# Both even-layer attentions of a half placed beside one down projection, in pairs of products; tensor-tensor masks; norm factors dealt out

## The chip, the cores and the metric

The kernel runs on the eight cores of one Trainium2 chip. Each core computes one of the eight sequences of the batch, alone, with no exchange between cores. The metric is the device time of the slowest core in microseconds (us).

## What is computed

Two decoder layers over a sequence of 2048 tokens and 1024 channels. The reference, cut to its stages:

```python
h = x
for i in range(2):
    h = h + 0.5 * swiglu(rms_norm(h, norm_ffn_a[i]), wg_a, wu_a, wd_a)       # 1024 -> 2816 -> 1024
    hn = rms_norm(h, norm_mix[i])
    mix = even_mixer(hn) if i == 0 else odd_mixer(hn)
    h = h + mix
    h = h + 0.5 * swiglu(rms_norm(h, norm_ffn_b[i]), wg_b, wu_b, wd_b)
    h = h + sigmoid(rms_norm(h, norm_ple[i]) @ ple_gate[i]) * (p[i] @ ple_proj[i])
return rms_norm(h, final_norm)

def even_mixer(h):   # two attentions on one projection
    out_a = dsa_attention(...)    # 8 query heads, one shared key and value head; an indexer's
                                  # scores pick the 256 best causal keys of each query
    ob = diff_attention(...)      # 4 heads: (softmax(q1 k1) - lam softmax(q2 k2)) v, causal, then a norm
    return concat(out_a, ob) @ w_out
```

`out_a` needs a search for each query's bound on the indexer's scores, which ends in a mask of 0 and 1, kept in DRAM (`mt_s`). `odd_mixer` is a mixture of dilated windows with 16 heads.

## The kernel before

**Tiling.** Channels lie on the 128 partitions, tokens on the free axis. The tokens are worked in two halves (h = 0, 1) of two chunks (a = 2h, b = 2h + 1) of 512. A product is one output block of 128 channels by 512 tokens. The order is one flat list of steps, written by `steps()`; each engine walks the same list and issues only its own part of each step, so the list sets the order on all engines. Where two strands are mixed, `spread` puts the groups of one evenly between the steps of the other (by the times of `MAIN_US`), and `weave` does so for the search of the bounds.

**Steps.** G is a gate and up product of a feed-forward (16 matmuls), D a part of a down product (22 matmuls in all, cut by `D_PARTS` into six parts of 3 and two of 2), O an output projection (8), P the gated embedding (10), J a quarter of a rotated projection (4), VB, VW and VO the value projections. SQ, NA, NF and NH are a norm: squares (ScalarE), their sum over channels (TensorE), the factor `rstd` (ScalarE) and, per NH, two blocks of `hn` (VectorE). `norm_end` is NA, NF and four NH.

**Attention.** A unit is one block of 128 keys. For the differential attention it is BE (two matmuls K·Q into banks 4 and 5, an exponential of up to 128x1024 by ScalarE into `eX`, on the diagonal a mask by VectorE) and, two units later, BV (four matmuls into banks 6, 7 and 3). For the top-k attention it is AE (two matmuls, exponential, and always a mask by `mt_of(i)`, line 1485) and AV (two matmuls into banks 6 and 7). BE and AE have one pair of score banks: the next unit's matmuls wait for the exponential of the last one. At the end of a run of units B1, B2, BQ, B3 (or AF, AG, AH) divide and store. For half 0 there are 48 units B and 36 units A, for half 1 there are 112 and 100. The two odd attentions (R in this text: steps RE, RV, UE, UV, 56 and 88 units) are built alike and run beside the down stages D(0,1,1) and D(1,1,0).

**Placement.** The differential attention of a half runs beside a down stage: D(0,0,1) for half 0 and D(1,0,0) for half 1. The top-k attention runs beside the next projections: `even_proj(1)` for half 0, `odd_proj(0)` for half 1. Its queries lie in `QA[h]`, at 100 KB for half 0 (inside `actt`, so it cannot be loaded before the down stage has ended) and at 146 KB for half 1; AH (line 1807) writes the result over the queries, and the output projection reads it there. The rotated projections write `t1`, `t2` (VectorE, line 1482), `stg` (GpSimd, line 1757) and store them to `fm_s` or `qk_s` (SyncE). MBL loads the differential result into `MB`, whose room is that of `stg`, after the last of these stores.

**Banks.** The main products take turns in the banks of RING: four, (0, 1, 2) beside even attentions and (0, 1) beside odd ones. NA takes one turn too.

Of the kernel before, what the change touches and what calls it, by code (L numbers as in the profile page):

```python
# [234 lines left out]

def diff_groups(h):
# [98 lines left out]
def parted(groups, last):  # L335

    groups = list(groups)
    n = 1 + max(k for k, g in enumerate(groups) if last in g)
    return groups[:n], groups[n:]


# [1731 lines left out]
```

## Time and profile before

| | us |
|---|---|
| median of 3 runs | 3472.32 |
| lowest, highest | 3469.13, 3472.49 |
| the profiled execution | 3469.57 |
| its span (slowest core, core 4) | 3468.0 |
| spans of the eight cores | 3445.2 to 3468.0 |
| TensorE busy | 3014.2 (87%) |
| VectorE, ScalarE, GpSimd busy | 1729.7, 1403.1, 875.8 |

Stages are told by their first and last TensorE instruction, in us from the span's start:

| stage | from | to | length |
|---|---|---|---|
| D(0,0,1) with attention B of half 0 | 592.9 | 720.5 | 127.6 |
| even_proj(1) with attention A of half 0 | 721.4 | 882.9 | 161.5 |
| wait, then wout(0,0) starts | 882.9 | 903.4 | 20.5 |
| D(1,0,0) with attention B of half 1 | 1450.1 | 1668.0 | 217.9 |
| odd_proj(0) with attention A of half 1 | 1668.1 | 1961.0 | 292.9 |
| even_proj(0), alone, to its last J | 270.4 | 362.7 | 92.3 |
| odd_proj(1), alone, to its last J | 2578.0 | 2669.6 | 91.6 |

An engine's busy time in a stretch is to be read against the length of the stretch, and "idle before" names who ended the waits. PEclk 1.00 is TensorE at 2.4 GHz; during the stretches at half of that it runs at 1.2 GHz.

### The profile page before, as it was taken

The numbers are of one execution on the slowest core, as the hardware profiler recorded it, in microseconds if no ns is written. First come the engines' busy times: TensorE is split into PE (matmuls) and PEld (weight loads), VectorE is DVE, ScalarE is ACT, GpSimd is POOL, SyncE is SP. The second block draws the span as 40 slices with busy tenths as digits, with TensorE's granted clock in tenths as the row PEclk, the third lists the DMA queues.
The fourth block names the chain that finished last, engine by engine and source line by source line (L and its number), as shares of the span: only waits on it lengthen the run. The fifth ranks groups of instructions, "written<-read, shape, count | busy, mean of one in ns | idle before, by whom it ended". The sixth has DMA issues, their size and how long they took to land.

```text
span 3468.0 us, 39704 instructions; the slowest of 8 cores (3445.2 to 3468.0 us)
## 1 busy us (share of the span) xinstructions
PE 3014.2 (87%) x14917; PEld 1286.1 (37%) x15216; DVE 1729.7 (50%) x2431; ACT 1403.1 (40%) x1874; POOL 875.8 (25%) x968
## 2 busy tenths in 40 slices
PE   7997698977699979999666899979998699988997
PEld 2443233322234434433221344534443244543442
DVE  2214597458589968522579622652114223655114
ACT  2111365643366646566444423742110214753113
POOL 0014332226212241111044300341026101233014
PEclk9999899999899999999888999989999899999998
DMA  7449434355433444422424453615367744556443
GB/s 133 77 74 212 90 72 86 72 147 143 87 61 65 70 58 84 100 58 62 116 71 97 94 109 77 140 34 98 70 113 193 161 83 88 158 132 131 76 64 76
DMA packets 165934, 341.01 MB, mean 98 GB/s; under 512 B 62576, under 2 KB 82800, under 8 KB 163696
## 3 DMA queue, kind: packets, MB, share of 16 engines
q0 software_dynamic: 55456, 190.41, 33.3%
q1 hardware_dynamic: 110288, 148.05, 13.5%
q8 instruction: 122, 2.00, 0.2%
q14 instruction: 68, 0.56, 0.1%
HBM read 465.88 MB, written 62.91 MB: 152 GB/s over the span
## 4 chain that ended last, share of the span: by engine, by line
PE 61%; DVE 15%; DMA 8%; ACT 7%; issue 5%; POOL 3%; SPq 1%; POOLq 0%; ACTq 0%; DVEq 0%
PE pp L1087 60%; DVE hn L1485 4%; DVE eX L1485 4%; DMA vO<-vs 2%; ACT eX L1332 2%; DVE t L1482 2%; DVE I L1485 2%; POOL stg L1757 1%; SPq L1826 1%; DMA fm_s<-stg 1%; DMA qk_s<-stg 1%; DVE mk L1490 1%; DMA vs<-vos 1%; DMA outT<-ot 1%; DVE act L1482 1%
## 5 line engine op out<-in xcount | busy, mean ns | idle before, releaser
L1087 PE MATMUL pp<-hn,w 128*128 128x512 bf16 x7071 | 1653.1, 388 | 124.5 <-DVE hn L1485 26.2
L1087 PEld LDWEIGHTS pp<-hn,w 128*128 128x128 bf16 x7232 | 699.2, 99 | 1023.9 <-issue 153.9
L1087 PE MATMUL pp<-act,w 128*128 128x512 bf16 x2712 | 653.0, 381 | 21.7 <-issue 9.9
L1482 DVE TENSOR_TENSOR act<-sg,pp 128x512 bf16<-128x512 f32 x352 | 240.4, 685 | 676.3 <-PE pp L1087 636.5
L1332 ACT ACTIVATE sg<-pp 128x512 f32<-128x512 f32 x416 | 247.3, 596 | 775.1 <-PE pp L1087 749.4
L1332 ACT ACTIVATE eX<-pp 128x1024 bf16<-128x1024 f32 (+3 forms) x296 | 282.4, 954 | 359.8 <-PE pp L1087 358.5
L1087 PEld LDWEIGHTS pp<-act,w 128*128 128x128 bf16 x2816 | 249.2, 98 | 319.8 <-issue 54.4
L1332 ACT ACTIVATE sq<-h 128x1024 bf16<-128x1024 f32 x144 | 151.1, 1055 | 454.3 <-DVE h L1485 236.8
L1757 POOL TENSOR_TENSOR stg<-t,t 128x512 bf16<-128x512 f32 x136 | 245.2, 1823 | 268.5 <-DVE t L1482 231.3
L1485 DVE SCALAR_TENSOR_TENSOR eX<-eX,mT 128x1024 bf16<-128x1024 bf16 x136 | 225.5, 1685 | 86.0 <-ACT eX L1332 65.3
L1485 DVE SCALAR_TENSOR_TENSOR hn<-h,gsb,rstd 128x512 bf16<-128x512 f32 x256 | 187.3, 800 | 99.3 <-ACT rstd L1332 99.2
L1744 POOL TENSOR_TENSOR sq<-sq,sq 128x1024 bf16<-128x1024 bf16 x68 | 150.3, 2211 | 236.9 <-ACT sq L1332 236.3
L1485 DVE SCALAR_TENSOR_TENSOR I<-rb,WI,I 128x512 f32<-128x512 f32 (+3 forms) x280 | 191.7, 685 | 23.2 <-ACT rb L1332 15.7
L1087 PE MATMUL pp<-eX,VA 128*128 128x512 bf16 x269 | 91.0, 422 | 119.2 <-DVE eX L1485 77.2
L1485 DVE SCALAR_TENSOR_TENSOR h<-pp,h 128x512 f32<-128x512 f32 x128 | 88.0, 688 | 212.7 <-PE pp L1087 211.8
L1482 DVE TENSOR_TENSOR t<-pp,rope 128x1024 f32<-128x1024 f32 x136 | 159.9, 1217 | 65.9 <-POOL stg L1757 44.1
L1332 ACT ACTIVATE eO<-pp 128x1024 bf16<-128x1024 f32 (+1 forms) x144 | 145.7, 1012 | 86.8 <-PE pp L1087 85.5
L1332 ACT ACTIVATE rb<-pp 128x1024 f32<-128x1024 f32 (+3 forms) x160 | 140.1, 892 | 98.9 <-PE pp L1087 74.7
L1332 ACT ACTIVATE mk<-I,bnd 128x512 bf16<-128x512 f32 (+6 forms) x105 | 142.5, 1357 | 28.4 <-POOL bnd L1791 22.0
L1490 DVE TENSOR_SCALAR_CACHE_REDUCE mk<-I,bnd 128x384 bf16<-128x384 f32 (+6 forms) x105 | 147.7, 1407 | 0.3
L1738 POOL DMA_DIRECT2D w<-ffn_b_wg x44 | 24.2, 549 | 356.2 <-PE pp L1087 340.8
L1764 POOL TENSOR_TENSOR h<-h,ptmp 128x512 f32<-128x512 f32 x64 | 87.8, 1378 | 95.3 <-DVE ptmp L1482 95.1
(109 smaller groups left out, 2378.7 us busy)
## 6 DMA issues: line engine op xcount, KB each, us to landing
w<-ffn_a_wg POOLq DMA_DIRECT2D x44, 512.0 KB, 6.5
w<-ffn_a_wu POOLq DMA_DIRECT2D x44, 512.0 KB, 7.8
w<-ffn_b_wg POOLq DMA_DIRECT2D x44, 512.0 KB, 5.7
w<-ffn_b_wu POOLq DMA_DIRECT2D x44, 512.0 KB, 7.9
w<-ffn_a_wd POOLq DMA_DIRECT2D x32, 512.0 KB, 6.6
hs<-h SPq DMA_DIRECT2D x8, 2048.0 KB, 12.0
h<-hs SPq DMA_DIRECT2D x8, 2048.0 KB, 15.0
w<-ffn_b_wd POOLq DMA_DIRECT2D x32, 512.0 KB, 6.8
```

The costliest lines, as they stand in the source:

```text
L1087: return pe.op(eng.matmul(out, lhsT=lhsT, rhs=rhs, start=start, stop=stop))
L1332: return act.op(eng.activation(out=out, in_=in_, func=func, scale=scale, **kw))
L1482: return dve.op(eng.tensor_tensor(out=out, in0=a, in1=b, op=op))
L1485: return dve.op(eng.scalar_tensor_tensor(out=out, in0=a, scalar=sc, in1=b, op0=op0, op1=op1))
L1490: return dve.op(eng.tensor_scalar(out=out, in0=a, scalar1=s1, scalar2=s2, op0=op0, **kw))
L1738: eng.dma_start(out=dst, in_=a).then_inc(sems[f"w{s[1] % NSLOT}"], 16)
L1744: pool.op(eng.tensor_tensor(out=total[:], in0=total[:], in1=sq[N("into", s)][:], op=ALU.add)).then_inc(sems["sa"], 1)
L1757: g = pool.op(eng.tensor_tensor(out=dst, in0=u, in1=v, op=op))
L1764: pool.op(eng.tensor_tensor(out=x, in0=x, in1=ptmp[m % 2][:], op=ALU.add)).then_inc(sems["ple"], 1)
L1826: eng.dma_start(out=out, in_=in_).then_inc(sems[name], 16)
```

## The change

- `even_groups(h)` joins both attentions of a half into one list, and `spread` puts it beside the down stage. The projections run alone.
- `D_PARTS` becomes eleven parts of two matmuls. The due SQ comes after part 4, and the norm of chunk a after part 6 of product (6, b), where it came after the whole of (6, b).
- There is one `QA`, at 146 KB, loaded at the start of the down stage (step QL with the waits of BL). For half 0 a step QM copies it to `MA` at 100 KB during `even_proj(1)`; the indexer's queries of half 1 (IL) wait for the copy.
- The top-k mask is multiplied by `tensor_tensor` instead of `scalar_tensor_tensor` with a factor of 1.0.
- In `wout_steps` and `ple_steps` the late norm is dealt out: NA and NF after d = 1, one NH after each of d = 2 to 5. `ple_steps` also takes the norm of chunk a one product earlier.
- Two loads of `h` in `odd_proj(1)` move from places 36 and 45 to 45 and 63.

```diff
-D_PARTS = ((0, 3), (3, 6), (6, 9), (9, 12), (12, 15), (15, 18), (18, 20), (20, 22))
+D_PARTS = tuple((f, f + 2) for f in range(0, NFC, 2))
...
-            for part in range(8):
+            for part in range(len(D_PARTS)):
                 yield ("D", l, ab, h, dd, c, part)
-                if part == 3:
+                if part == 4:
                     yield from due
                     due = []
+                if part == 6 and d == dd == 6 and c == b:
+                    yield from norm_end(nxt, a)
             if dd % 2:
                 due = [("SQ", nxt, c, d2)]
-            elif d2 == 3 and c == b:
-                yield from norm_end(nxt, a)
...
 def wout_steps(l, h, nxt, late=()):
     a, b = 2 * h, 2 * h + 1
+    late = list(late)
     for c in (a, b):
         for d in range(8):
             yield ("O", l, h, d, c)
-            if c == a and d == 1:
-                yield from late
+            if c == a and late and d > 0:
+                yield from late[:2] if d == 1 else late[d:d + 1]
...
+def even_groups(h):
+
+    run, tail = parted(diff_groups(h), ("BV", 2 * h + 1, 3, 8 * h + 7))
+    sums = list(topk_groups(h))
+    end = [s for g in tail for s in g]
+    return run + [[], end[:1], [], [], [], end[1:2] + sums[0], [], end[2:] + sums[1]] + sums[2:]
...
-    run, tail = parted(diff_groups(0), ("BV", 1, 3, 7))
-    yield from spread(down_steps(0, 0, 1, 1), run, 0.05, 0.98)
+    yield ("QL", 0)
+    yield from spread(down_steps(0, 0, 1, 1), even_groups(0), 0.04, 0.98)
     yield ("RING", (0, 1, 2, 3))
-    yield ("QL", 0)
-    yield from spread(even_proj(1, late_norm(1, 1), {8: [("HS", 3, 0)], 31: [("IL", 1)], 40: [("HL", 0, 0)], 49: [("HL", 1, 0)],
-                                                     80: [("MBL", 0)]}, [("HS", 2, 0)]), tail + list(topk_groups(0)), 0.07, 0.94)
+    yield from even_proj(1, late_norm(1, 1), {8: [("HS", 3, 0)], 22: [("QM",)], 31: [("IL", 1)], 40: [("HL", 0, 0)], 49: [("HL", 1, 0)],
+                                              80: [("MBL", 0)]}, [("HS", 2, 0)])
...
-    run, tail = parted(diff_groups(1), ("BV", 3, 3, 15))
-    yield from spread(down_steps(1, 0, 0, 5), run, 0.05, 0.99)
+    yield ("QL", 1)
+    yield from spread(down_steps(1, 0, 0, 5), even_groups(1), 0.04, 0.99)
...
-                    stt(x, x, 1.0, mt_of(i)[:, j, :].unsqueeze(1).to_broadcast([128, 8, 128]), ALU.mult, ALU.mult).then_inc(sems["em"], 1)
+                    tt(x, x, mt_of(i)[:, j, :].unsqueeze(1).to_broadcast([128, 8, 128]), ALU.mult).then_inc(sems["em"], 1)
```

Three places show what moves. The first is TensorE in the middle of the top-k attention of half 1. `QA,KA` is the score product of a unit, `eX,VA` its value product, `hn,w` a projection, `act,w` a down product. Before:

```order
1765 L1087 MATMUL pp<-hn_58,w_74 128x512 x4
1766 L1087 MATMUL pp<-eX_143,VA_154 128x512 x2
1767 L1087 MATMUL pp<-QA_117,KA_153 128x512 x2
1768 L1087 MATMUL pp<-hn_58,w_74 128x512 x4
1769 L1087 MATMUL pp<-eX_144,VA_154 128x512 x2
1770 L1087 MATMUL pp<-QA_117,KA_153 128x512 x2
```

Between two units stood four matmuls of a projection. The same place now:

```order
1682 L1098 MATMUL pp<-act_70,w_80 128x512 x2
1683 L1098 MATMUL pp<-eX_142,VA_154 128x512 x2
1684 L1098 MATMUL pp<-QA_116,KA_153 128x512 x2
1685 L1098 MATMUL pp<-act_70,w_80 128x512 x2
1686 L1098 MATMUL pp<-eX_143,VA_154 128x512 x2
1687 L1098 MATMUL pp<-QA_116,KA_153 128x512 x2
1688 L1098 MATMUL pp<-eX_144,VA_154 128x512 x2
1689 L1098 MATMUL pp<-QA_116,KA_153 128x512 x2
1690 L1098 MATMUL pp<-act_70,w_80 128x512 x2
```

Now two matmuls of a down product stand there, or none. The second place is VectorE in that attention; `t` are the rotation's two products. Before:

```order
1159 L1485 SCALAR_TENSOR_TENSOR eX_142<-eX_142,mT_160 128x1024
1160 L1482 TENSOR_TENSOR t_59_101<-pp,rope_100 128x1024
1161 L1482 TENSOR_TENSOR t_61_103<-pp,rope_100 128x1024
1162 L1485 SCALAR_TENSOR_TENSOR eX_143<-eX_143,mT_160 128x1024
```

Near the end of that attention now (`hn` is the norm of chunk a, `h_55` the residual sum of product (6, b)):

```order
1164 L1496 TENSOR_TENSOR eX_142<-eX_142,mT_160 128x1024
1165 L1499 SCALAR_TENSOR_TENSOR hn_58<-h_54,gsb_43,rstd_67 128x512 x8
1166 L1496 TENSOR_TENSOR eX_143<-eX_143,mT_160 128x1024
1167 L1496 TENSOR_TENSOR eX_144<-eX_144,mT_160 128x1024
```

The rotation has left the attention, and eight norm blocks have come between its last masks. The third place is VectorE at the end of D(1,1,0) and the start of the gated embedding (`ptmp`) behind it. Before:

```order
1626 L1482 TENSOR_TENSOR eO_176<-eO_176,bandm_184 128x1024
1627 L1482 TENSOR_TENSOR eO_177<-eO_177,bandm_184 128x1024
1628 L1485 SCALAR_TENSOR_TENSOR h_55<-pp,h_55 128x512
1629 L1485 SCALAR_TENSOR_TENSOR hn_58<-h_54,gsb_43,rstd_67 128x512 x8
1630 L1696 COPY tot_178<-pp 64x512 x2
1631 L1485 SCALAR_TENSOR_TENSOR h_55<-pp,h_55 128x512
1632 L1482 TENSOR_TENSOR ptmp_82<-sg_71,pp 128x512
1633 L1482 TENSOR_TENSOR ptmp_81<-sg_72,pp 128x512
1634 L1485 SCALAR_TENSOR_TENSOR hn_59<-h_55,gsb_43,rstd_67 128x512 x8
```

Now:

```order
1628 L1499 SCALAR_TENSOR_TENSOR hn_58<-h_54,gsb_43,rstd_67 128x512 x8
1629 L1496 TENSOR_TENSOR eO_177<-eO_177,bandm_184 128x1024
1630 L1499 SCALAR_TENSOR_TENSOR h_55<-pp,h_55 128x512
1631 L1710 COPY tot_178<-pp 64x512 x2
1632 L1499 SCALAR_TENSOR_TENSOR h_55<-pp,h_55 128x512
1633 L1496 TENSOR_TENSOR ptmp_82<-sg_71,pp 128x512
1634 L1496 TENSOR_TENSOR ptmp_81<-sg_72,pp 128x512
1635 L1496 TENSOR_TENSOR ptmp_82<-sg_71,pp 128x512
1636 L1499 SCALAR_TENSOR_TENSOR hn_59<-h_55,gsb_43,rstd_67 128x512 x2
1637 L1496 TENSOR_TENSOR ptmp_81<-sg_72,pp 128x512
```

The norm of chunk a (`hn_58`) now stands ahead of a mask and of the residual sum of (6, b); the norm of chunk b (`hn_59`) is cut into pairs.

## Rows read from the trace of the kernel before

**Rows 1.** The spans: all cores, then core 4, then the dies.

```profile
core 4: 3468.0 us, clock 0.954
die 0 (median of its cores): 3458.6 us, clock 0.955
die 1 (median of its cores): 3461.4 us, clock 0.954
```

**Rows 2.** Busy time of each engine by stage, core 4.

```profile
core 4: us, PE busy (x) PEld busy (x) DVE busy (x) ACT busy (x) POOL busy (x), PEclk, DMA share, GB/s
191.20:267.70 76.50, 76.12 (x348) 34.71 (x356) 13.13 (x20) 10.00 (x10) 14.59 (x16) 1.00 0.49 95
592.90:720.50 127.60, 124.53 (x637) 50.21 (x651) 56.30 (x96) 73.18 (x102) 23.91 (x30) 1.00 0.32 66
721.40:876.00 154.60, 112.16 (x490) 40.63 (x501) 117.08 (x104) 56.55 (x76) 82.88 (x56) 0.90 0.61 158
876.00:903.40 27.40, 8.45 (x66) 4.34 (x64) 4.11 (x8) 4.67 (x15) 7.23 (x9) 0.71 0.78 166
1450.10:1668.00 217.90, 204.53 (x1014) 70.67 (x1035) 58.44 (x98) 136.25 (x164) 24.68 (x31) 0.98 0.26 56
1668.10:1961.00 292.90, 202.57 (x776) 60.56 (x790) 221.56 (x163) 130.75 (x163) 103.94 (x62) 0.88 0.42 100
270.40:362.70 92.30, 76.19 (x348) 33.46 (x356) 46.48 (x47) 8.64 (x18) 45.35 (x43) 0.91 0.91 205
2578.00:2669.60 91.60, 75.08 (x316) 31.54 (x324) 38.75 (x37) 7.43 (x19) 45.22 (x36) 0.93 0.85 209
2669.60:2716.10 46.50, 15.78 (x65) 6.53 (x65) 4.71 (x4) 3.46 (x11) 16.76 (x13) 0.72 0.85 182
2903.00:3075.20 172.20, 155.24 (x1541) 88.74 (x1572) 104.50 (x141) 124.86 (x145) 37.30 (x31) 1.00 0.50 126
```

**Rows 3.** The costliest groups by line and shape while attention A of half 1 runs.

```profile
L1485 DVE SCALAR_TENSOR_TENSOR eX<-eX,mT 128x1024 bf16<-128x1024 bf16 x100 | 166.0, 1689 | 58.8 <-ACT eX L1332 52.6 <-DMA mT<-mt_s 6.0
L1332 ACT ACTIVATE eX<-pp 128x1024 bf16<-128x1024 f32 x100 | 102.4, 1024 | 143.3 <-PE pp L1087 142.6
L1087 PE MATMUL pp<-eX,VA 128*128 128x512 bf16 x199 | 68.2, 428 | 81.1 <-DVE eX L1485 57.9 <-DVE ra L1666 23.2
L1482 DVE TENSOR_TENSOR t<-pp,rope 128x1024 f32<-128x1024 f32 x32 | 37.6, 1216 | 0.2
```

**Rows 4.** Tiles mT and farm: durations in ns, least, median, longest.

```profile
L1485 DVE SCALAR_TENSOR_TENSOR eX<-eX,mT x136: 1207/1225/3159, 755.4 to 1950.9; 128x1024 bf16<-128x1024 bf16 x136
```

```profile
L1482 DVE TENSOR_TENSOR eO<-eO,farm x80: 679/692/1868, 2148.3 to 3065.7; 128x1024 bf16<-128x1024 bf16 x80
```

**Rows 5.** Timeline of TensorE loads and ScalarE beside D(1,0,0): start, us, what.

```profile
1562.85 0.10 PEld L1087 LDWEIGHTS pp<-qd,kd 64*128 64x128 bf16 x2 [0.86 <-ACT eX L1332]
1563.17 0.11 PEld L1087 LDWEIGHTS pp<-act,w 128*128 128x128 bf16 x2 [0.23 <-issue]
1564.48 0.10 PEld L1087 LDWEIGHTS pp<-qd,kd 64*128 64x128 bf16 x2 [0.23 <-ACT eX L1332]
...
1564.92 1.02 ACT L1332 ACTIVATE eX<-pp 128x1024 bf16<-128x1024 f32 x1 [0.60 <-PE pp L1087]
```

**Rows 6.** Timeline beside D(1,1,0): an exponential and the next score product.

```profile
2954.58 1.02 ACT L1332 ACTIVATE eO<-pp 128x1024 bf16<-128x1024 f32 x1 [0.68 <-PE pp L1087]
2955.66 0.26 PEld L1087 LDWEIGHTS pp<-qO,kO 64*128 64x128 bf16 x8 [0.37 <-ACT eO L1332]
```

**Rows 7.** Timeline of SyncE at the ends of even_proj(1) and odd_proj(1).

```profile
882.13 1.17 SPq L1826 DMA_DIRECT2D fm_s<-stg  x2
894.69 0.38 SPq L1826 DMA_DIRECT2D MB<-mb_s  x1
```

```profile
2687.00 1.17 SPq L1826 DMA_DIRECT2D qk_s<-stg  x2
2698.13 0.38 SPq L1826 DMA_DIRECT2D MO<-mo_s  x1
```

**Rows 8.** Timeline of VectorE and TensorE from the end of D(0,1,1) into the embedding.

```profile
2280.49 6.56 DVE L1485 SCALAR_TENSOR_TENSOR hn<-h,gsb,rstd 128x512 bf16<-128x512 f32 x8 [1.57 <-ACT rstd L1332]
2288.02 1.44 PE L1087 MATMUL pp<-hn,w 128*128 128x512 bf16 x3 [5.14 <-DVE h L1485]
...
2298.34 5.39 DVE L1485 SCALAR_TENSOR_TENSOR hn<-h,gsb,rstd 128x512 bf16<-128x512 f32 x8 [1.96 <-ACT rstd L1332]
2304.47 1.01 PE L1087 MATMUL pp<-hn,w 128*128 128x512 bf16 x2 [3.97 <-DVE ptmp L1482]
```

More of the change, by code:

```diff
@@ L107, in ple_steps @@
     a, b = 2 * h, 2 * h + 1
+    late = list(late)
     for c in (a, b):
@@ L110, in ple_steps @@
             yield ("P", l, h, d, c)
-            if c == a and d == 1:
-                yield from late
+            if c == a and late and d > 0:
+                yield from late[:2] if d == 1 else late[d:d + 1]
             if d > 1 and d % 2 == 0:
                 yield ("SQ", nxt, c, d // 2 - 1)
-            if c == b and d == 1:
+            if c == b and d == 0:
                 yield ("SQ", nxt, a, 3)
-            if c == b and d == 3:
+            if c == b and d == 2:
                 yield ("NA", nxt, a)
                 yield ("NF", nxt, a)
-            if c == b and d > 3:
-                yield ("NH", nxt, a, d - 4)
+            if c == b and 2 < d < 7:
+                yield ("NH", nxt, a, d - 3)
     yield ("SQ", nxt, b, 3)
@@ L233, in paired, with parted @@
         yield [s]
+def parted(groups, last):
+    groups = list(groups)
+    n = 1 + max(k for k, g in enumerate(groups) if last in g)
+    return groups[:n], groups[n:]
 def diff_groups(h):
@@ L251, in diff_groups @@
                     out.append(("AL", h))
-                    if h:
-                        out.append(("QL", h))
+                else:
+                    out += [("ML", 8 * h + k) for k in range(2 if h else 4)]
         yield out
-    yield [("ML", 8 * h + k) for k in range(2 if h else 4)]
+def even_groups(h):
[3 more added lines that the diff above has]
+    return run + [[], end[:1], [], [], [], end[1:2] + sums[0], [], end[2:] + sums[1]] + sums[2:]
 def topk_groups(h):
@@ L332, in spread @@
         yield from g
[L335 to L339, printed above, removed]
 def start_steps():
@@ L378, in steps @@
     yield ("BL", 1, 1)
-    run, tail = parted(diff_groups(1), ("BV", 3, 3, 15))
-    yield from spread(down_steps(1, 0, 0, 5), run, 0.05, 0.99)
+    yield ("QL", 1)
+    yield from spread(down_steps(1, 0, 0, 5), even_groups(1), 0.04, 0.99)
     yield ("RING", (0, 1, 2, 3))
-    yield from spread(odd_proj(0, late_norm(5, 0), {8: [("HS", 1, 1)], 36: [("HL", 2, 0)], 45: [("HL", 3, 0)], 71: [("MBL", 1)]},
-                               [("HS", 0, 1)]), tail + list(topk_groups(1)), 0.0, 0.95)
+    yield from odd_proj(0, late_norm(5, 0), {8: [("HS", 1, 1)], 36: [("HL", 2, 0)], 45: [("HL", 3, 0)], 71: [("MBL", 1)]}, [("HS", 0, 1)])
     yield from wout_steps(0, 1, 2)
@@ L393, in steps @@
     yield from down_steps(1, 0, 1, 5)
-    yield from odd_proj(1, late_norm(5, 1), {8: [("HS", 3, 1)], 36: [("HL", 0, 1)], 45: [("HL", 1, 1)], 71: [("MOL", 0)]},
+    yield from odd_proj(1, late_norm(5, 1), {8: [("HS", 3, 1)], 45: [("HL", 0, 1)], 63: [("HL", 1, 1)], 71: [("MOL", 0)]},
                         [("HS", 2, 1)])
@@ L643, in count @@
             A.up("mm", s)
-            if part == 7:
+            if part == len(D_PARTS) - 1:
                 A.give(A.bank[s][0], ("res", A.up("res", s)))
@@ L747, in count @@
             A.up("al", s, by=16 * (h + 2))
+        elif k == "QM":
+            A.mark(s, "af", "mm", "gu")
+            A.up("qm", s, by=16)
         elif k == "QL":
-            A.mark(s, "mm", "gu")
+            A.mark(s, *SEARCH_DONE, *ROWS_DONE)
             A.up("ql", s, by=16)
@@ L1000, in build_program @@
         MB = tile("MB", [128, 4, 1024], BF16, 92)
-        QA = [tile("QA", [128, 4, 1024], BF16, o) for o in (100, 146)]
+        QA = tile("QA", [128, 4, 1024], BF16, 146)
+        MA = tile("MA", [128, 4, 1024], BF16, 100)
         MO = tile("MO", [128, 8, 1024], BF16, 92)
@@ L1528, in vector @@
                        ALU.mult).then_inc(sems["gu"], 1)
-                elif k == "D" and s[6] == 7:
+                elif k == "D" and s[6] == len(D_PARTS) - 1:
                     l, ab, h, d, c, _ = s[1:]
@@ L1879, in sync @@
                     sp.wait_ge("sc", N("sc", s))
+                    if h:
+                        sp.wait_ge("qm", 16)
                     dma(QI[:], fm_d[h, 0:4].rearrange("i p t -> p i t"), "il")
```

25 lines of the change are left out of this document (16 added, 9 removed).

## The prediction, made before the changed kernel was timed

> **What bounds the kernel now.** I read the spans first: all eight cores lie within 23 us and both dies at the same clock, so core 4 speaks for the run [rows 1]. The profiled execution took 3469.57 us around a span of 3468.0, and the median is 3472.32: the sum below is made against the execution and 2.8 us are added at the end. TensorE is the bound of most stages, so the next view is the busy time by stage [rows 2]. A down stage alone takes 76.5 us at full clock, 352 matmuls of 0.217. Four stages are the change's own.
>
> D(0,0,1) with attention B: 127.6 us, TensorE 124.5 busy. D(1,0,0) with B: 217.9, TensorE 204.5 busy. These are nearly full. In the two projection stages with attention A TensorE is busy for 112 of 154.6 and 203 of 292.9 us, at a mean clock of 0.90 and 0.88, and VectorE for 117 and 222 [rows 2]. There VectorE is the pacemaker: in half 1 the masks take 1.69 us each, 166 us in all, and the value products waited 58 us for them and 23 us for the copies `ra` [rows 3]. A mask alone takes 1.21 to 1.23 us; the mean is higher since some take up to 3.16 [rows 4].
>
> **Cost of a unit.** From one score product to the next beside D(1,0,0), with a pair of down matmuls between, are 1.63 us [rows 5]; less the pair (0.43) a full B unit costs TensorE 1.20. An A unit has the same score products (0.32, from 1562.85 to 1563.17 [rows 5]) and two value matmuls instead of four: 0.32 + 0.43 = 0.75. Besides, there is a floor from the single pair of score banks: score product to exponential 0.44 (1564.48 to 1564.92), exponential 1.02 [rows 5], release 0.06 (2955.60 to 2955.66 [rows 6]): 1.52 us, call it 1.53. A unit costs the greater of its TensorE work and 1.53. Diagonal units are narrower; in full widths B is 36 units in half 0 and 100 in half 1.
>
> **Check on the stages before.** TensorE's own sum is 76.5 + 36 x 1.20 = 120 for D(0,0,1), which took 127.6, and 76.5 + 100 x 1.20 = 196.5 for D(1,0,0), which took 217.9. So 8 and 21 us are waits: divisions of the sums on ScalarE, squares between exponentials, accumulators not yet copied.
>
> **Half 0, down stage after.** By the new order 21 of the 48 B units and 14 of the 36 A units have one pair before them or none, the others two or more. TensorE's sum: 76.5 + 43 + 36 x 0.75 = 146.5. The 14 A units cost 1.53 instead of 1.18: +5. Waits of B as before: +8. Eight ends of an A run, where the next value product waits for `ra` and two logarithms: about 1 us each with down work in between, +8 (before they cost 23 us in seven cases in half 1 [rows 3], in a stage where VectorE was late anyway). The norm block, below: +6. Together 174 us.
>
> **Half 0, projections after.** Alone, the same code took 92.3 us to its last J in half 0 [rows 2]. I take that. From the last J to the output projection there were 27.4 us: last stores at 882.1, their landing and MBL at 894.7, its load until 903.4 [rows 7]. This chain stays, since MB lies in `stg`'s room: 27.4. Sum with the gap of 1: 174 + 1 + 92.3 + 27.4 = 295 against 310.5 (592.9 to 903.4). **-15.5.** QL, QM and QI add 1 MB transfers to SyncE's queue; QM stands ahead of stores that wait for GpSimd anyway. Free while the stores keep up; if not, up to the time of one such load, 9 us by the nearest row (MBL to 903.4), is added. It cannot gain.
>
> **Half 1, down stage after.** 112 B units: 79 with one pair (1.63), 30 with none (1.53 instead of 1.20). B's part holds 91 pairs: 120 + 91 x 0.43 + 30 x 0.33 = 169. A's part: 98 of its units have at most one pair, 98 x 1.53 + 5 for the other two = 155. Three us of down pairs at the end. Waits of B 21; of A 18 (eight run ends of 1.8, as nothing covers them here, and eight squares that add 0.45 each); the norm block 6. That is 372 us. TensorE has 0.75 + 0.8 x 0.43 = 1.1 us of work in 1.53 in A's part and waits for ScalarE in between. Whether the clock holds there is open: it was 0.98 beside B and 1.00 beside D(1,1,0), where such waits occur too, but 0.88 in the odd projection, where TensorE waited for VectorE [rows 2]. At 0.88 a quarter of the time runs at 1.2 GHz, where a unit costs 2.2 instead of 1.53: some 12 us of 155. It may also hold: 0. I take 8. Together 380.
>
> **Half 1, projections after.** Alone the odd projections took 91.6 us to the last J [rows 2]. The last store is issued 17.3 us after it and lands after 11 more (2698.1) [rows 7], and MBL's 1 MB took until 903.4 from 894.7, 8.7: 37. Before, this chain lay hidden behind the values. 380 + 0.1 + 91.6 + 37 = 509 against 510.9 (1450.1 to 1961.0). **-2.** So in the larger half the work leaves VectorE's queue and meets the score banks instead: 212 units cannot run faster than 324 us.
>
> **Masks in the tensor-tensor form.** The like multiplication of `eO` by a broadcast `farm` takes 0.69 us [rows 4]; 136 masks fall from 1.2-3.2 to 0.7. With 1.53 us between units and two units of slack that is off the path: worth nothing beyond leaving VectorE free in the sums above. If they stayed at 1.69, VectorE would have 100 x 1.69 plus copies and sums in A's part and the stage would be 20 us longer. The Trainium skill ("SBUF — State Buffer", Who interferes with whom) says that a VectorE instruction with two inputs in SBUF contends with a GpSimd instruction that reads SBUF, whatever its form. The longest masks of 3.16 us and the longest `farm` of 1.87 agree. By it the new form alone would not rid the masks of waits; moving them away from the rotation does, since GpSimd is busy for 25 of 218 us beside the down stage and for 104 of 293 beside the projections [rows 2].
>
> **Pairs in the odd attentions.** A pair more or less evens out what stands between units: D(1,1,0) had one part of three in 57 gaps and two in 31. Such a gap costs 2.2 with two threes and 1.55 with one; with two pairs 1.77 in 74 gaps. That is about 4 us of 172.2; in D(0,1,1) less than 1. **-4.**
>
> **Norms dealt out.** In the embedding eight norm blocks (5.39 us) hold the next `ptmp`, and TensorE sat idle for 3.97 [rows 8]. In pairs (1.35 + 0.69 a product) they fit into a product's 2.2 us. There are four such stages and one output projection with a late norm: -4 each, with the half-clock stretch that follows kept: **-18**. At the end of the four plain down stages the first product waits some 2 us for `hn`; the norm starts two pairs or 1.7 us earlier: **-6**.
>
> **What the earlier norm costs.** In D(0,1,1) and D(1,1,0) the norm now stands on VectorE ahead of the residual sum of (6, b), whose bank product (7, b) needs (two banks, and NA takes a turn). VectorE is held from NA for 2.5 us of `rstd` and 6.56 [rows 8], then a mask and the sum; TensorE reaches (7, b) about 4.5 us after NA, so it stalls 6 us. But the wait of 5.14 behind D(0,1,1) [rows 8], and about 2 behind D(1,1,0), mostly goes. **+5 for both.** In the even stages three banks let (7, b) start, but masks stand behind the norm: the 6 us above.
>
> Sum: -15.5 - 2 - 4 - 18 - 6 + 5 = -40.5. 3469.6 - 40.5 + 2.8 = 3432 us.
>
> **Rivals.** (1) The score banks cost more than their floor. D(1,1,0) with its 88 units took 172.2 us, 1.96 a unit, over a floor of 1.53 [rows 2]. At 1.96 the 212 units of half 1 take 415 us and the stage 427 with its start, norm and tail instead of 380, half 0 some 5 more: +52, so 3484, slower than before. It decides from a mean of 1.85 a unit on. For it: that stage; against: its units carried 2.2 us of TensorE work in a third of gaps. Half way, at 1.83, it gives 3458. (2) The waits overlap instead of adding, and the clock holds: half 1's down stage comes near 212 x 1.6 = 340 and half 0's near 160. -54: 3378. For it: nearly every wait I add is ScalarE or VectorE time for which TensorE has down pairs ready; against: TensorE runs its queue in order, and D(1,0,0) lost 21 us despite threes in each gap. (3) The projections alone in half 1 suffer more, since they carry the copy QM and saves and loads of `h`: DMA share 0.85 to 0.91 when alone [rows 2]. +10 to +20: about 3447. (4) That nothing moves: the order shows that it does.
>
> **How the numbers follow.** Forecast 0.47 (3412 to 3452), rival 1 in full 0.11, half way 0.14, rival 2 0.16, rival 3 0.12. A measurement of this kernel can tell about 0.2%, 7 us. Faster by more: all but rival 1 in full and a little of its half-way case: 0.84; within: 0.06; slower: 0.10. The range of 8 in 10 leaves out rival 1 in full and the far side of rival 2: 3385 to 3470.
>
> **What would show it.** The span from the first down matmul to the last A unit: 174 in half 0, 380 in half 1. Spacing of exponentials in A near 1.55 between run ends, with TensorE's score loads released by ScalarE. Masks at 0.69. Projections to the last J near 92 in both halves, then 27 and 37 us to the output projection. In the embedding no wait of 4 us on `ptmp`; a new one of 6 us on `h` ahead of (7, b) beside the odd attentions. I am wrong if exponentials stand 1.9 apart, or if ScalarE and not the chain is full.

## The result and the profile after

The median of the changed kernel is 3510.38 us over four runs (3505.48 to 3511.88), that of the kernel before 3471.66 over four. The ratio is 1.011 with a 95% interval of 1.0093 to 1.0128: slower by 1.1%, where 3432 was forecast and the range ended at 3470. In some executions one die shows a lower clock than the other and takes longer; the numbers below are from executions without that, or from the undisturbed die and its median core.

The spans of all cores after, with their clocks:

```profile
core 0: 3488.6 us, clock 0.959
core 1: 3508.8 us, clock 0.956
...
core 7: 3472.9 us, clock 0.962
die 0 (median of its cores): 3499.5 us, clock 0.957
die 1 (median of its cores): 3489.5 us, clock 0.957
```

Die 0 is 41 us and die 1 is 28 us longer than before, at nearly the same clock [rows 1], so the loss is in the program. Since single cores differ by 36 us, stages are compared below by the median of the eight cores (a stage runs from its first TensorE instruction to the next stage's first):

| stage | before | predicted | after |
|---|---|---|---|
| D(0,0,1) | 128.5 | 174 + 1 | 202.1 |
| even_proj(1) and its tail | 183.4 | 119.7 | 120.4 |
| D(1,0,0) | 217.9 | 380 | 395.3 |
| odd_proj(0) and its tail | 292.8 | 128.7 | 131.8 |
| D(0,1,1), D(1,1,0) | 317.2 | +1 | 320.9 |
| D(0,0,0), D(1,0,1), D(0,1,0), D(1,1,1) | 323.4 | -6 | 325.5 |
| P(0,0), P(0,1), P(1,0), P(1,1), O(1,1) | 232.8 | -18 | 234.3 |

The median core went from 3458.6 to 3492.1, +33.5; the rows of the table give 10.6 + 16.4 + 3.7 + 2.1 + 1.5 = 34.3. The sum ahead was -40.5, so the stages miss it by 75 us. The last row needs care: a stage ends there where the next gate product starts. Counted on to the next down stage, these five are together 4.5 us shorter than before and not 1.5 longer; the norm of chunk a, which now starts one product earlier, moves waits from the gate stage into the embedding (in e7 against e6 below the embeddings are 2 to 4 us longer, and the two gate stages right behind one are as much shorter).

The busy time by stage after, on core 1, to be held against [rows 2] (the same columns; whole stages and stretches in this order): D(0,0,1), even_proj(1) with its tail, D(1,0,0), its part with attention A alone, odd_proj(0) with its tail.

```profile
core 1: us, PE busy (x) PEld busy (x) DVE busy (x) ACT busy (x) POOL busy (x), PEclk, DMA share, GB/s
587.30:789.30 202.00, 166.12 (x795) 57.92 (x796) 96.92 (x155) 124.81 (x165) 35.38 (x41) 0.97 0.25 54
789.40:915.60 126.20, 87.08 (x423) 38.06 (x422) 49.73 (x53) 8.96 (x27) 53.50 (x54) 0.88 0.93 220
1464.00:1861.30 397.30, 319.48 (x1435) 90.95 (x1436) 142.58 (x219) 254.60 (x292) 34.64 (x40) 0.94 0.17 40
1659.40:1859.60 200.20, 143.34 (x555) 35.16 (x555) 95.11 (x133) 120.88 (x131) 19.19 (x16) 0.89 0.12 28
1861.40:1999.80 138.40, 89.33 (x390) 38.16 (x388) 43.78 (x42) 11.55 (x32) 64.95 (x55) 0.86 0.84 192
```

VectorE fell from 222 us in odd_proj(0) to 143 in the whole of D(1,0,0): it no longer sets the pace, as meant. But TensorE now stands idle for 57 of 200 us in A's part, and for 49 of 138 us in the projections, which have no attention beside them. The costliest groups while attention A of half 1 runs after (1659.4 to 1859.6), against [rows 3]:

```profile
L1346 ACT ACTIVATE eX<-pp 128x1024 bf16<-128x1024 f32 x100 | 102.3, 1023 | 73.5 <-PE pp L1098 73.5
L1496 DVE TENSOR_TENSOR eX<-eX,mT 128x1024 bf16<-128x1024 bf16 x100 | 71.2, 715 | 101.1 <-ACT eX L1346 100.8
L1098 PE MATMUL pp<-eX,VA 128*128 128x512 bf16 x199 | 67.2, 423 | 34.8 <-DVE ra L1680 20.3 <-DVE eX L1496 14.3
L1098 PE MATMUL pp<-QA,KA 64*128 64x512 bf16 x200 | 42.5, 421 | 16.5 <-ACT eX L1346 16.3
```

Masks fell from 1689 to 715 ns, and the value products' wait for them from 57.9 to 14.3 us. The wait for `ra` hardly moved: 23.2 us before, 20.3 after. It is now the larger of the two waits of the value products, in a stage where the prediction gave its eight run ends 1.8 us each. The longest of the seven gaps between runs, on TensorE, ScalarE and VectorE (start, us, what, the idle time before and who ended it):

```profile
1745.21 0.59 PE L1098 MATMUL pp<-eX,VA 128*128 128x512 bf16 x2
1746.01 0.39 PE L1098 MATMUL pp<-QA,KA 64*128 64x512 bf16 x2 [0.21 <-ACT eX L1346]
1746.33 0.61 PE L1098 MATMUL pp<-act,w 128*128 128x512 bf16 x2
1749.93 1.01 PE L1098 MATMUL pp<-eX,VA 128*128 128x512 bf16 x2 [2.99 <-DVE ra L1680]
```

```profile
1746.50 1.02 ACT L1346 ACTIVATE eX<-pp 128x1024 bf16<-128x1024 f32 x1 [0.55 <-PE pp L1098]
1747.55 1.20 ACT L1346 ACTIVATE rd<-pp 64x512 f32<-64x512 f32 x2
1751.52 1.02 ACT L1346 ACTIVATE eX<-pp 128x1024 bf16<-128x1024 f32 x1 [2.78 <-PE pp L1098]
```

```profile
1747.56 0.69 DVE L1496 TENSOR_TENSOR eX<-eX,mT 128x1024 bf16<-128x1024 bf16 x1 [0.81 <-ACT eX L1346]
1748.28 1.39 DVE L1680 COPY ra<-pp 64x512 f32<-64x512 f32 x2
```

The old run's last value products end at 1745.8 (1745.21 + 0.59), but their copies stand on VectorE behind the mask of the next run's first unit, which waits for its exponential (1746.50 + 1.02), and the logarithms on ScalarE stand behind that exponential. The copies end at 1749.67. The next exponential starts 1751.52 - 1746.50 = 5.02 us after the last one; less the usual 1.57 this run end costs 3.45 us. On core 1 the seven of half 1 are spaced 4.26 to 5.02, 4.55 on average, so one costs 3.0 us and the seven cost 21 us; the seven of half 0 cost 21 us too. One more long gap in half 1, 6.36 us, stands where VectorE works the eight norm blocks ahead of a mask. The other exponentials of half 1 are 1.69 us apart on average (median of all 1.57), those of half 0 1.78.

### The profile page after: what moved, and what is told of

The parts are those of the page before. It is cut to its first block, busy times and chain, and to the rows that moved or that the text cites. A ratio compares the mean times of both kernels' runs of the same rounds, so it can differ in the third digit from the quotient of the medians.

```text
span 3508.8 us, 40002 instructions; the slowest of 8 cores (3472.9 to 3508.8 us)
## 1 busy us (share of the span) xinstructions
PE 3036.9 (87%) x15216; PEld 1282.1 (37%) x15216; DVE 1617.2 (46%) x2431; ACT 1402.4 (40%) x1874; POOL 828.5 (24%) x968
## 4 chain that ended last, share of the span: by engine, by line
PE 55%; DVE 15%; ACT 10%; DMA 9%; issue 6%; POOL 4%; SPq 1%; ACTq 0%; DVEq 0%; POOLq 0%
PE pp L1098 55%; ACT eX L1346 5%; DVE hn L1499 4%; DVE mk L1504 2%; DVE I L1499 2%; DMA fm_s<-stg 2%; DMA qk_s<-stg 2%; DMA vs<-vos 2%; POOL stg L1771 2%; DVE act L1496 1%; SPq L1840 1%; POOL h L1778 1%; ACT sq L1346 1%; DMA vO<-vs 1%; ACT L1346 1%
## 5 line engine op out<-in xcount | busy, mean ns | idle before, releaser
L1098 PE MATMUL pp<-hn,w 128*128 128x512 bf16 x7232 | 1625.5, 383 | 121.0 <-DVE t L1496 38.2
L1098 PE MATMUL pp<-act,w 128*128 128x512 bf16 x2816 | 699.8, 387 | 19.8 <-DVE h L1499 12.2
L1499 DVE SCALAR_TENSOR_TENSOR hn<-h,gsb,rstd 128x512 bf16<-128x512 f32 x256 | 203.8, 863 | 135.8 <-ACT rstd L1346 135.8
L1771 POOL TENSOR_TENSOR stg<-t,t 128x512 bf16<-128x512 f32 x136 | 196.1, 1465 | 160.3 <-DVE t L1496 78.6
L1496 DVE TENSOR_TENSOR eX<-eX,mT 128x1024 bf16<-128x1024 bf16 x136 | 98.9, 730 | 140.4 <-ACT eX L1346 140.1
L1098 PE MATMUL pp<-sq,mats 128*128 128x512 bf16 x168 | 52.7, 420 | 78.0 <-ACT vos L1346 30.4
L1346 ACT ACTIVATE vos<-pp 128x256 bf16<-128x256 f32 x64 | 20.6, 381 | 248.9 <-PE pp L1098 149.1
```

What stands on the lines that cost most here:

```text
L1098: return pe.op(eng.matmul(out, lhsT=lhsT, rhs=rhs, start=start, stop=stop))
L1346: return act.op(eng.activation(out=out, in_=in_, func=func, scale=scale, **kw))
L1496: return dve.op(eng.tensor_tensor(out=out, in0=a, in1=b, op=op))
L1499: return dve.op(eng.scalar_tensor_tensor(out=out, in0=a, scalar=sc, in1=b, op0=op0, op1=op1))
L1771: g = pool.op(eng.tensor_tensor(out=dst, in0=u, in1=v, op=op))
```

## The experiments

Eleven kernels were run. Ratios are to the kernel before in the same batch (medians 3474.4, 3478.0, 3475.2), with 95% intervals.

**The mask form, alone.** The kernel before with one line changed:

```diff
-                    stt(x, x, 1.0, mt_of(i)[:, j, :].unsqueeze(1).to_broadcast([128, 8, 128]), ALU.mult, ALU.mult).then_inc(sems["em"], 1)
+                    tt(x, x, mt_of(i)[:, j, :].unsqueeze(1).to_broadcast([128, 8, 128]), ALU.mult).then_inc(sems["em"], 1)
```

> The kernel before with nothing changed but the mask: tensor-tensor form. Theory V (VectorE was the pacemaker of the top-k attention beside the projections, and the form alone frees it): masks fall from 1.69 to about 0.75 us each, odd_proj(0) with the attention of half 1 from 292.8 to about 235 us and even_proj(1) from 183.4 to about 160, the kernel to about 3390. Rival S (the score banks and the order of the units set that stage too): 20 us or less, 3450.

Ratio 0.9788 (0.972 to 0.9856); lowest run 3401.57. The median core falls by 68.5 us to 3390.1: odd_proj(0) from 292.8 to 250.7, even_proj(1) from 183.4 to 160.3, and no other stage moves by more than 1 us. odd_proj(0) was expected at 235. Its groups in the odd projections (1650.4 to 1887.3):

```profile
L1482 DVE TENSOR_TENSOR eX<-eX,mT 128x1024 bf16<-128x1024 bf16 x100 | 106.7, 1087 | 76.7 <-ACT eX L1332 71.3 <-DMA mT<-mt_s 5.3
L1087 PE MATMUL pp<-eX,VA 128*128 128x512 bf16 x199 | 63.7, 403 | 50.1 <-DVE eX L1482 33.4 <-DVE ra L1666 16.5
```

and its odd_proj(0) as a stretch, core 1:

```profile
1643.90:1894.30 250.40, 190.97 (x790) 59.22 (x789) 162.26 (x163) 131.00 (x163) 86.22 (x62) 0.93 0.48 114
```

The whole gain of the new form is to be had where the attention stood. VectorE has 162 us to do instead of 222, and the clock rises from 0.88 to 0.93. The masks average 1087 ns beside the rotation's GpSimd sums and 715 beside the down stage, but they cost 1689 in the old form. That GpSimd is the cause can be read from e1 itself: of the 800 masks of half 1 on its eight cores, the 372 during which GpSimd runs nothing take 691 ns on average and the others 1419.

**The placement with the old form.** The changed kernel with the opposite edit.

> The changed kernel with the masks back in scalar-tensor-tensor form. Masks 1.21 us instead of 0.69, seldom longer since GpSimd is mostly idle there. The mask stands in the chain at each end of a top-k run (ahead of the copies) and just touches the spacing of 1.57 between units. Theory R (run ends cost most): 0.5 us at 16 ends and 0.1 to 0.2 at 136 units, 3525 to 3540. Rival (masks are off the path, as the prediction had it): 3510, no change.

Ratio 1.0162 (1.0102 to 1.0223), median 3537.5: +27 us over the changed kernel. D(0,0,1) grows from 202.1 to 215.5, D(1,0,0) from 395.3 to 410.9. The masks average 1.25 us there in half 1 and 1.30 in half 0. So masks of that length are on the path in the new place too, and the rival of this run (no change) fell. The prediction itself had set 20 us for half 1 if the masks stayed at 1.69. All the other edits together, with the old mask form, cost 1.6%.

**The run ends.** First, the copies of a finished run (AF) ahead of the next unit's score, exponential and mask:

```diff
+        if any(s[0] == "AF" for s in g):
+            g = sorted(g, key=lambda s: ("AV", "AF").index(s[0]) if s[0] in ("AV", "AF") else 2)
```

> The changed kernel with the step AF (copies ra, logarithms rd) ahead of AE in its group, so that VectorE copies the sums before it waits for the next mask. Theory R: a run end costs 3.4 us over the spacing of 1.57 because the copies stand behind an exponential and a mask; with the copies first it costs about 1.8 (the logarithms now delay the exponential), 15 ends: -24, 3486. Rival S (spacing of the score banks is the loss, run ends are not): within 5 us of 3510.

Second, attention A's sums in two bank pairs by turns, so that the new run needn't wait for the copies (the main products then have two banks):

```diff
-                A.take(s, 6, 7)
+                p = A.next("accA", (6, 2))
+                A.take(s, p, p + 1)
```

> The changed kernel with the sums of the top-k runs in banks (6, 7) and (2, 3) by turns, main products in banks (0, 1) from the last differential run on. Theory R: TensorE no longer waits at run ends; ScalarE's logarithms still cost about 1.3 us each there, and the two main banks cost some 5 us at the end of the stage: half 1's stage 395 to about 382, half 0's 202 to about 188, kernel 3482. Rival S: no gain, or a loss from the missing main bank, 3510 to 3520.

e3: ratio 1.0034 (1.0013 to 1.0055), median 3491.1. e4: 1.0003 (0.9984 to 1.0023), median 3477.4, so -33 from the changed kernel's 3510.38 and -28.7 on the median core; D(0,0,1) 188.8, D(1,0,0) 376.8, but odd_proj(0) 135.9 instead of 131.8. Its two stretches and the value products' waits in half 1:

```profile
594.20:782.80 188.60, 163.51 (x795) 57.82 (x796) 97.38 (x155) 124.82 (x165) 35.74 (x41) 0.98 0.27 60
1453.10:1830.30 377.20, 309.71 (x1435) 88.82 (x1436) 143.47 (x219) 254.40 (x292) 34.59 (x40) 0.97 0.19 43
```

```profile
L1101 PE MATMUL pp<-eX,VA 128*128 128x512 bf16 x199 | 63.9, 404 | 15.0 <-DVE eX L1500 14.8
```

The wait for `ra` is gone. By the kernel's median e3 takes 19 us off and e4 33, by the ratios 26 and 37; the median spans of the dies over all executions are 3496.0 for the changed kernel, 3467.3 in e3 and 3464.9 in e4. So the run ends are worth about 30 us, and most of that comes back by order alone. In e4 the clock in D(1,0,0) is 0.97 instead of 0.94: what is gained is the gaps together with the half-clock stretches behind them. Even so the placement only comes back to the kernel before.

**The same order of copies without the placement.** e1 with the copies first.

> The kernel before with tensor-tensor masks, and AF ahead of AE in its group. It asks whether the run ends cost anything where the top-k attention stands beside projections, whose work is finer and whose score banks are less pressed. Theory R: up to 1.7 us at each of 15 run ends, but partly hidden by projection work: odd_proj(0) 250.7 to about 244, even_proj(1) 160.3 to about 156, kernel 10 us under the same without it (3401 to 3391). Rival: VectorE's rotation and not the run ends sets that stage: 0 to -3.

Ratio 0.9784 (0.9724 to 0.9843), lowest 3391.14; median core -10.3 against e1, from odd_proj(0) 250.9 to 243.2 and even_proj(1) 158.7 to 154.5. The ratio alone could not tell it from e1 (0.9788). The same reordering gives a third of what it gave in the new place; that four matmuls of a projection stand in each gap here is the likely reason and was not tested.

**Pairs alone.** e1 with the down stages in pairs (`D_PARTS`, the due SQ after part 4, the spreading costs for D scaled by two thirds; the norm at its old place).

> The kernel before with tensor-tensor masks and down products in pairs, everything else in its old place. The prediction gave pairs 4 us in the odd attentions; in D(1,0,0), where three and a unit cost 1.85 us against a floor of 1.57, they may give up to 10 more: 3390 to 3396. Rival: the pairs cost something of their own (more parts, and so more issue), which the changed kernel's D(1,1,0) hints at, 179.1 instead of 175.6: 3401 or above.

Ratio 0.9783 (0.9705 to 0.9861), lowest 3392.91; median core -4.6 against e1: D(0,1,1) 141.3 to 137.6, D(1,1,0) 174.8 to 173.2, D(1,0,0) no gain (217.9, 218.9). D(0,1,1) differs by up to 14 us between the cores of one run (138 to 152 in e1), so only the 1.6 us of D(1,1,0) is clear.

**Norms back in one block.** The changed kernel with the late norm in one block and the norm of chunk a after (6, b).

```diff
-                if part == 6 and d == dd == 6 and c == b:
-                    yield from norm_end(nxt, a)
...
+            elif d2 == 3 and c == b:
+                yield from norm_end(nxt, a)
...
-            if c == a and late and d > 0:
-                yield from late[:2] if d == 1 else late[d:d + 1]
+            if c == a and d == 1:
+                yield from late
```

> The changed kernel with both norm edits undone: the late norm in one block again, the norm of chunk a after product (6, b). Theory N (the dealt blocks run beside GpSimd's sums and the earlier norm stalls product (7, b), so both bring nothing): P(0,1) back to about 48.3, D(1,1,0) from 179.1 to about 173, D(0,1,0) from 92.3 to 88, the even attentions' stages 2 to 6 us shorter, the plain down stages 1.7 longer; kernel 3500. By the prediction's reckoning (dealing is worth 18, the plain ends 6, the stalls cost 17): 3517.

Ratio 1.0057 (1.0033 to 1.0081), lowest 3493.65; median core 3481.5, -10.6. Faster without the norm edits: D(1,1,0) -5.1, D(0,1,0) -4.8, D(0,0,1) -4.2, D(1,1,1) -1.6, D(0,1,1) -1.2. Slower without them: the four embeddings +6.2 together, D(0,0,0) and D(1,0,1) +1.7 each. The kernel came out as expected (3500, median 3499.8). This kernel and e6 also isolate the placement, for they have the same masks, pairs and late norms: half 0's two stages together 286.9 in e6 and 317.5 here, half 1's 468.1 and 530.2, the kernel 3385.6 and 3481.5 on the median core. **The placement alone costs 93 us by its four stages**; in the 96 us of the whole kernel stand also the norm of chunk a in the embeddings, one product earlier here, and two loads of `h`.

**Why dealt norm blocks brought little.** The changed kernel with the embedding's sum on GpSimd cut to 8 of its 512 columns (the rest of the sum is left out):

```diff
-                    pool.op(eng.tensor_tensor(out=x, in0=x, in1=ptmp[m % 2][:], op=ALU.add)).then_inc(sems["ple"], 1)
+                    pool.op(eng.tensor_tensor(out=x[:, 0:8], in0=x[:, 0:8], in1=ptmp[m % 2][:, 0:8], op=ALU.add)).then_inc(sems["ple"], 1)
```

> Leaves work out: in the gated embedding GpSimd adds only 8 of 512 columns. The rest is the changed kernel. Theory N: the pairs of norm blocks take 2.42 us there instead of 1.35 because GpSimd's sum runs beside them; with the short sum they fall to about 1.4 and each embedding from 46.1 to about 43. Rival (a pair of blocks is slow for another reason, such as waits between them): they stay at 2.4.

P(0,1) falls from 48.6 to 40.0 us, P(1,0) from 46.2 to 39.0, P(1,1) from 46.1 to 38.9. That is more than the norm pairs alone can give (4 x 1.0 us), since the rest of the embedding is rid of the sum too. VectorE and GpSimd in P(0,1) of the changed kernel, core 1:

```profile
2345.80 2.42 DVE L1499 SCALAR_TENSOR_TENSOR hn<-h,gsb,rstd 128x512 bf16<-128x512 f32 x2
2348.14 0.67 DVE L1496 TENSOR_TENSOR ptmp<-sg,pp 128x512 f32<-128x512 f32 x1
```

```profile
2345.96 1.71 POOL L1778 TENSOR_TENSOR h<-h,ptmp 128x512 f32<-128x512 f32 x1 [3.08 <-DVE ptmp L1496]
2348.89 1.71 POOL L1778 TENSOR_TENSOR h<-h,ptmp 128x512 f32<-128x512 f32 x1 [1.23 <-DVE ptmp L1496]
```

The same place of this experiment, core 5, VectorE and then GpSimd:

```profile
2341.64 1.41 DVE L1499 SCALAR_TENSOR_TENSOR hn<-h,gsb,rstd 128x512 bf16<-128x512 f32 x2
2342.96 0.68 DVE L1496 TENSOR_TENSOR ptmp<-sg,pp 128x512 f32<-128x512 f32 x1
...
2345.48 2.68 DVE L1499 SCALAR_TENSOR_TENSOR hn<-h,gsb,rstd 128x512 bf16<-128x512 f32 x2
```

```profile
2344.32 2.62 POOL L1758 TENSOR_TENSOR sq<-sq,sq 128x1024 bf16<-128x1024 bf16 x1
```

A pair of `hn` takes 1.41 us when GpSimd is free and 2.4 to 2.7 when GpSimd works on SBUF beside it (its sum, or here once the adding up of squares). Each dealt pair follows a `ptmp`, which is just what releases GpSimd's sum: dealing the block out puts every pair beside a sum. In one block before, none met one; the eight on core 4 before, and in P(0,1) after on core 1 (durations in ns: least, median, longest):

```profile
L1485 DVE SCALAR_TENSOR_TENSOR hn<-h,gsb,rstd x8: 746/746/751, 2298.3 to 2303.0; 128x512 bf16<-128x512 f32 x8
```

```profile
L1499 DVE SCALAR_TENSOR_TENSOR hn<-h,gsb,rstd x8: 739/1748/2009, 2345.8 to 2356.5; 128x512 bf16<-128x512 f32 x8
```

**A second pair of score banks.** The changed kernel with attention A's score products in banks (4, 5) and (2, 3) by turns:

```diff
-            A.take(s, 4, 5)
+            p = A.next("scores", (4, 2)) if k == "AE" else 4
+            A.take(s, p, p + 1)
```

> The changed kernel with the score products of the top-k attention in banks (4, 5) and (2, 3) by turns (main products in two banks from the last differential run on); sums in (6, 7) as before. Theory R + S (a top-k unit runs on the chain of one pair of score banks, 1.57 us, and each run end costs 3.4 more): without the chain a unit falls to TensorE's 1.2 or ScalarE's 1.1 us, half 1's stage 395 to about 365, half 0's 202 to about 192; the run ends stay; kernel 3470. Rival (run ends alone made the stage slow, the chain is as wide as TensorE's own work): within 8 us of 3510.

Ratio 1.0102 (1.0061 to 1.0142), median 3508.87: nothing for the kernel, as the rival had it, where 3470 was expected. D(1,0,0) falls by 8.7 us, D(0,0,1) rises by 2.9 and the projections by 3 to 4 each. The down products have two banks here instead of three, which may hide part of a gain. The exponentials and the weight loads in attention A of half 1, core 0:

```profile
1747.36 1.02 ACT L1348 ACTIVATE eX<-pp 128x1024 bf16<-128x1024 f32 x1 [0.27 <-PE pp L1100]
1748.91 1.02 ACT L1348 ACTIVATE eX<-pp 128x1024 bf16<-128x1024 f32 x1 [0.52 <-PE pp L1100]
1750.20 1.02 ACT L1348 ACTIVATE eX<-pp 128x1024 bf16<-128x1024 f32 x1 [0.27 <-PE pp L1100]
```

```profile
1748.41 0.10 PEld L1100 LDWEIGHTS pp<-QA,KA 64*128 64x128 bf16 x2 [0.42 <-ACT eX L1348]
1749.16 0.11 PEld L1100 LDWEIGHTS pp<-eX,VA 128*128 128x128 bf16 x2 [0.66 <-DVE eX L1498]
...
1750.71 0.11 PEld L1100 LDWEIGHTS pp<-eX,VA 128*128 128x128 bf16 x2 [0.57 <-DVE eX L1498]
```

Here exponentials stand 1.55 and 1.29 us apart, a mean of 1.42. Over all of attention A in half 1 on this core the median is 1.54 where it was 1.57, and the mean, with the run ends, 1.86 where it was 1.94. Instead of for its banks TensorE now waits for the mask ahead of the value product (0.66 and 0.57 us above). So the next chain, through ScalarE and VectorE, lies close under the banks' floor; that it sets the new spacing is read from these waits and was not tested apart.

**The best of each side.** e10 is e9 with copies first and norms in one block, the best that the placement gave here; e11 is the kernel before with the mask form, copies first, pairs, and the late norm dealt out, so the change without its placement and without the earlier norm.

> The changed placement with all that the runs so far have shown to help it: two pairs of score banks, copies first, both norms as before. If placement itself is not at fault but only its chain and run ends, it should reach the kernel before with tensor-tensor masks (about 3400). If the chip is simply short of work to lay beside the projections once they run alone, where GpSimd, transfers and the last load leave TensorE idle, it stays 40 us or more behind: 3440 to 3455. The second is expected.

> The old placement with tensor-tensor masks, copies first, down products in pairs and the late norm dealt out, the norm of chunk a where it was. Gains measured one by one on undisturbed cores: 68 + 10 + 5 + about 6 from the dealing: 3380 to 3388 against 3472.

e10: ratio 0.9975 (0.9951 to 1.0000), median 3465.9; D(0,0,1) 186.5, D(1,0,0) 371.2. So it stays further behind than either side of its expectation. It has copies first, not the two bank pairs for the sums of e4. e11: 0.9754 (0.9705 to 0.9804), median 3394.6, lowest 3380.07, the fastest kernel of all, though its ratio does not part it from e1. Its cores do, against dies of 3395.5 and 3390.1 in e1:

```profile
die 0 (median of its cores): 3370.0 us, clock 0.963
```

## Why the prediction was wrong

**Where the 75 us lie.** By the table of stages the two of half 0 missed their term by 26 us, the two of half 1 by 18, the norm edits by some 28 (of which 6 only moved to the gate stages), the odd attentions by 3. The step that failed most is the cost of attention A beside the down stage, above all in half 0: 174 us were summed and 202.1 measured.

**What an attention A unit costs is a difference of stages.** Subtracting the stage without it gives its price in both places, for 36 and 100 units:

| place of attention A | half 0 | half 1 |
|---|---|---|
| beside projections, before | (183.4 - 120.4) / 36 = 1.75 | (292.8 - 131.8) / 100 = 1.61 |
| beside projections, new masks (e1) | (160.3 - 120.4) / 36 = 1.11 | (250.7 - 131.8) / 100 = 1.19 |
| beside the down stage, old masks (e2) | (215.5 - 128.5) / 36 = 2.42 | (410.9 - 217.9) / 100 = 1.93 |
| beside the down stage, new masks | (202.1 - 128.5) / 36 = 2.04 | (395.3 - 217.9) / 100 = 1.77 |

(The down stage rows hold the other edits too: the norm block is 4.2 us of half 0.) The old place is the cheap one with either form of the mask, by 0.3 to 0.7 us a unit with the old and by 0.6 to 0.9 with the new. The reason shows in TensorE's idle time. The odd projections alone leave it idle for 49 us (138.4 - 89.3), and with attention A beside them for 59 (250.4 - 191.0, e1): the two kinds of waits fall together. D(1,0,0) with attention B leaves it idle for 13 us (217.9 - 204.5), and with A as well for 78 (397.3 - 319.5): there A's waits come on top. The prediction took A's waits in the projections as a reason to move it and did not price the new mask form in the old place, where it brings more than the whole change was to bring.

**Step by step.** What held: the floor of 1.53 in half 1 (the 10th to 60th percentiles of the spacing of exponentials in A are 1.57; TensorE's score loads are released by ScalarE); B's part of D(1,0,0), 169 + 21 = 190, measured 193.6 on core 1 to its last product; the projections alone, 119.7 and 128.7 reckoned, 120.4 and 131.8 measured, so that QL and QM cost next to nothing; 6 us of stall ahead of (7, b), measured 6.3 beside D(1,1,0) and 6.8 beside D(0,1,1). The pairs came out right by luck: -4 was reckoned for D(1,1,0) and next to nothing for D(0,1,1), and of the -4.6 in e6 D(1,1,0) has 1.6.

What missed, by the terms of the sum:

- *"Masks ... off the path: worth nothing"*: the form is worth 68.5 us in the old place (e1) and 27 in the new (e2). This is no part of the 75 us, for the sum took the short masks as given. But it left out what the change was to be held against. The rows were there: 58 us of waits for them [rows 3]. The step only asked what they cost after the move, and did not see that undoing those waits needs no move.
- *Run ends, "about 1 us each" and "eight run ends of 1.8"*: 21 us in each half where 8 and 14.4 were summed, so 13 and 7 us short. Without the wait for `ra` D(0,0,1) is 13.3 us shorter and D(1,0,0) 18.5 (e4). What was not priced is what stands ahead of the copies in each queue: exponential 1.02, mask 0.69, then the copies 1.39, and behind them a value product that takes 1.01 us where the one before took 0.59.
- *Half 0's down stage, 174*: measured 202.1. Of the 28 us the run ends are 13; the norm block is none, with 4.2 (e7) where 6 was taken. Between run ends the exponentials stand 1.78 us apart on average. Of this rest it is known that TensorE was busy for 166 us, where the sum had 146.5: with A it rose by 166.1 - 124.5 = 41.6 us for 36 units, 1.15 each, and in half 1 by (319.5 - 204.5) / 100 = 1.15, where 0.75 had been taken. In half 1 a score pair shows 0.42 us instead of 0.32 and a value pair 0.67 instead of 0.43, at a clock of 0.89. With 0.8 of a down pair a unit then fills 1.5 of its 1.53 us, which leaves next to nothing to overlap the waits. How much of it the half-clock stretches make was not measured apart.
- *Half 1's down stage, 380*: measured 395.3. The run ends are 7 of the 15 us and B's part 4; the rest stays open.
- *Norms dealt out, -18*: e7, which undoes it, gives the embeddings 6.2 us more. The pair was priced at 1.35 from a block that no GpSimd work met [rows 8], and takes 2.42.
- *Plain ends -6, earlier norm +5*: D(0,0,0) and D(1,0,1) gave 1.8 each, but D(0,1,0) lost 4.2 and D(1,1,1) 1.4. In D(0,1,0) the first product behind the stage now waits 3.5 us for the residual sum, which stands behind the norm block of chunk a. D(1,1,0) lost 3.5. In the even stages it cost 4 in half 0 and nothing that shows in half 1, where 6 each was taken.

**The rivals.** Rival 1 (3484) had the sign and came nearest by the kernel's time, but by luck. It put D(1,0,0) at 427, and 395.3 is nearer to the forecast's 380; it gave half 0 only 5 us more, and 27 were lost there. Its sign, exponentials 1.9 apart, holds for the mean of A in half 1 (1.94), but not by its mechanism: the median is 1.57, the run ends and the norm block make most of the difference, and a second pair of score banks gave the kernel nothing (e9). D(1,1,0)'s 1.96 a unit was a sign of the same waits at run ends and clock, or of others; no run here tells. Rival 2 (the waits overlap) is not borne out even by e4, whose stage of 376.8 has the `ra` waits removed and still is 37 above its 340. Rival 3's projections suffered by 3 us, not by 10 to 20. A rival was missing: that the old place is the cheaper one, and with new masks better than both kernels.

**The contention rule.** The masks under the rotation took 1087 ns, against 715 beside the down stage, and `hn` 1.41 us a pair alone and 2.42 beside GpSimd's sum. The Trainium skill ("SBUF — State Buffer", Who interferes with whom) says that a VectorE instruction with two inputs in SBUF contends with a GpSimd instruction that reads SBUF. The trace agrees for both, 1087 against 715 ns and 2.42 against 1.41 us. The prediction used the rule for the masks and not for the norm blocks it dealt into GpSimd's busy time.

## What to carry to other kernels

Before work is moved to another stage, price it in both places as the difference of the stage with and without it, and with every other edit of the change already made in the old place: here the cheaper instruction alone was worth more there than the whole change was to bring. A stage is a good host when its own waits can fall together with those of the guest; that the guest frees another engine is worth nothing by itself. When a queue of small units is placed where less work stands between them, read each engine's queue at the seams of the queue (copies, logarithms, first unit of the next run), for what stands ahead of the seam in each queue is paid there in full.

## What the hardware showed that was not expected

- A VectorE `scalar_tensor_tensor` of 128x512 in f32 with both tensors in SBUF takes 746 ns in the undisturbed block and 1748 (median of 8) beside GpSimd sums, which themselves last 1.71 us there; with the sum cut to 8 columns most pairs are back at 1.41 us.
- The same contention does not wipe out the difference of the forms: beside the rotation's sums bf16 masks of 128x1024 average 1689 ns as `scalar_tensor_tensor` and 1087 as `tensor_tensor`, 1225 and 693 by the median.
- The same work ran at a lower granted clock where TensorE had more and longer gaps: 0.94 in D(1,0,0) with the run ends and 0.97 without the wait for `ra` (e4), 0.88 in odd_proj(0) with the old masks and 0.93 with the new.
